# Feed-forward passes of 8, 8, 2 and 4 slices, with the last four slices' gate-up, down-projection and LN2 interleaved by column group

## The chip, the cores and the metric

The kernel runs on all 8 NeuronCores of one Trainium2 chip, as one program per core with its own data: core c takes prompt sequence c (16 meta tokens and 2048 tokens) and 16 of the 128 sample tokens. The weights are the same for all. The cores don't talk to each other. The metric is the device time of the slowest core in microseconds (us). The engines of a core are TensorE (PE in the profile), VectorE (DVE), ScalarE (ACT), GpSimd (POOL) and SyncE (SP); POOL and SP here do little but issue transfers.

## What is computed

One layer of a decoder trunk: an input projection, two recurrent groups (RG-LRU and gated linear attention), an output projection with LayerNorm (LN1), and a SwiGLU feed-forward part with LayerNorm (LN2). The change touches the last part alone:

```
h = _layer_norm(DEEPNORM_ALPHA * h + mix, ln1_g, ln1_b)
ffn = jnp.einsum('btf,fd->btd', jax.nn.silu(jnp.einsum('btd,df->btf', h, wg)) * jnp.einsum('btd,df->btf', h, wu), wd)
h = _layer_norm(DEEPNORM_ALPHA * h + ffn, ln2_g, ln2_b)
```

The model width is 1024, the feed-forward width is 2816 = 22 slices of 128. Each core has 2096 token columns (2064 prompt, 16 empty, 16 sample). The normalized h of LN2 is the output `y_p`, `y_s`.

## The kernel before, in words

The program is written by a small scheduler class (`Sched`): every operation is appended to its engine's list in the order of the Python code, with the keys that it reads and writes; the class turns the keys into semaphore waits. Each engine then runs its own list strictly in that order. A key stands for a whole buffer ("ymT3" is one slice of 2096 columns, "bank5" one PSUM bank of 512 f32 columns), so the order of the Python code is the order of the work.

The feed-forward part, from 749 us of the profiled span to its end, works on five column groups (`NTL`: four of 512 and one of 48) and on seventeen row tiles (`TILES`: sixteen of 128 tokens and one of 48), in three passes over the 22 slices (`FPASS`: 8, 7 and 7). A pass has two halves:

- Gate-up: for each slice and each column group, 8 matmuls for gate and 8 for up (line 910), each group of 8 into one PSUM bank; then Silu of the gate bank on ACT into the buffer `stmp` (line 915), and the product with the up bank on DVE into `ymT` (line 918). `stmp` has two halves and the column group's number modulo 2 chooses one. `hT` holds LN1's output transposed.
- Down-projection: for each row tile, two halves of 512 output columns, one matmul for each slice of the pass (line 937) into a pair of banks, then one DVE addition of the pair onto the residual `big` (line 944). The first pass also adds the LN1 bias by a short matmul (line 933) and scales the residual (line 942).

In the last pass each row tile's addition is followed at once by LN2 of that tile: two `bn_stats` and `bn_aggr` on DVE (lines 324 to 328), a square root on ACT (line 331), reciprocal and a product on DVE (lines 334, 336), the normalization on ACT into `ht` (line 951), gain and bias on DVE (lines 954, 957), and the store to `y_p` on SP's queue.

Banks are taken in rotation by two counters: `nextbank()` gives the gate-up halves one bank each, and `nextpair()` gives the down-projection a pair (0,1), (2,3), (4,5) or (6,7) in turn. By the counters, when the gate-up of the feed-forward part begins, 215 banks have been given out and no pair since line 823. The weights come on POOL's queue (line 144, where every DMA is recorded): `wgu` has two slots of one slice (gate and up) and is filled one slice ahead; `ws` holds the down weights of a whole pass and is refilled after the pass's last down matmul. Two transfers that write the same key follow each other: the second is issued when the first has landed.

Of the kernel before, what the change touches and what calls it, by code (L numbers as in the profile page):

```python
# [166 lines left out]
def build_nc():  # L167
# [37 lines left out]
    with es:  # L205
# [676 lines left out]
        flist = [f0 + fl for (f0, nf) in FPASS for fl in range(nf)]  # L882
        wgu_emitted = [0]

        def emit_wgu_upto(idx):
            while wgu_emitted[0] <= min(idx, NF - 1):
                j = wgu_emitted[0]
                f = flist[j]
                S.dma("pool", wgu_v[:, j % 2, 0, :, :], wg_r[:, :, 128 * f:128 * f + 128], writes=["wgu%d" % (j % 2)])
                S.dma("pool", wgu_v[:, j % 2, 1, :, :], wu_r[:, :, 128 * f:128 * f + 128], writes=["wgu%d" % (j % 2)])  # L890
                wgu_emitted[0] += 1
# [4 lines left out]
        for pi, (f0, nf) in enumerate(FPASS):
            if pi == 1:
                load_gb(1, lnb[2])
            for fl in range(nf):
# [1 line left out]
                slot = fcount % 2
                emit_wgu_upto(fcount + 1)
                fcount += 1
                wk = "wgu%d" % slot
                for n in range(5):
                    n0, N = NTL[n]
                    bg, bu = nextbank(), nextbank()
                    for (g, b) in ((0, bg), (1, bu)):
                        for k in range(8):
                            S.op("pe", lambda e, k=k, g=g, b=b, n0=n0, N=N, slot=slot: e.matmul(  # L910
                                ps[:, b, 0:N], lhsT=wgu_v[:, slot, g, k, :], rhs=hT[:, k, n0:n0 + N],
                                start=(k == 0), stop=(k == 7)),
                                reads=[wk, "hT%d" % k], writes=["bank%d" % b], signal=(k == 7))
                    sp_ = n % 2
                    S.op("act", lambda e, bg=bg, N=N, sp_=sp_: e.activation(out=stmp[:, sp_, 0:N], in_=ps[:, bg, 0:N],  # L915
                                                                           func=AF.Silu),
                         reads=["bank%d" % bg], writes=["stmp%d" % sp_])
                    S.op("dve", lambda e, bu=bu, n0=n0, N=N, fl=fl, sp_=sp_: e.tensor_tensor(  # L918
                        out=ymT[:, fl, n0:n0 + N], in0=stmp[:, sp_, 0:N], in1=ps[:, bu, 0:N], op=ALU.mult),
                        reads=["stmp%d" % sp_, "bank%d" % bu], writes=["ymT%d" % fl])  # L920
            last = (f0 + nf == NF)
            first = (f0 == 0)
            emit_wgu_upto(fcount + 1)
            for i in range(17):
                c0, P = TILES[i]
                par = i % 2
                hi = big[:P, i * 1024:(i + 1) * 1024]
                bk = "big%d" % i
                mb0 = nextpair()
                for half in range(2):  # L930
                    b = mb0 + half
                    if first:
                        S.op("pe", lambda e, half=half, P=P, b=b: e.matmul(
                            ps[0:P, b, :], lhsT=onesb[0:33, 0:P], rhs=hlb[0:33, 1, 512 * half:512 * half + 512],
                            start=True, stop=False), reads=["onesb", "brow1"], writes=["bank%d" % b], signal=False)
                    for fl in range(nf):
                        S.op("pe", lambda e, fl=fl, half=half, c0=c0, P=P, b=b, first=first, nf=nf: e.matmul(  # L937
                            ps[0:P, b, :], lhsT=ymT[:, fl, c0:c0 + P], rhs=ws[:, fl, 512 * half:512 * half + 512],
                            start=(fl == 0 and not first), stop=(fl == nf - 1)),
                            reads=["ws", "ymT%d" % fl], writes=["bank%d" % b], signal=(fl == nf - 1))  # L940
                if first:
                    S.op("dve", lambda e, P=P, hi=hi: e.tensor_tensor(out=hi, in0=hi, in1=gb[:P, 1, :], op=ALU.mult),
                         reads=[bk, "gb1"], writes=[bk])
                S.op("dve", lambda e, mb0=mb0, P=P, hi=hi: e.tensor_tensor(  # L944
                    out=hi.rearrange("p (a c) -> p a c", c=512), in0=hi.rearrange("p (a c) -> p a c", c=512),
                    in1=ps[0:P, mb0:mb0 + 2, :], op=ALU.add),
                    reads=[bk, "bank%d" % mb0, "bank%d" % (mb0 + 1)], writes=[bk])
                if last:
                    hk = "ht%d" % par
                    ln_stats(hi, P, par, rn[:P, par, 0:1], rn[:P, par, 1:2], [bk], "st2_%d" % par)  # L950
                    S.op("act", lambda e, P=P, par=par, hi=hi: e.activation(  # L951
                        out=ht[:P, par, :], in_=hi, func=AF.Identity, scale=rn[:P, par, 0:1], bias=rn[:P, par, 1:2]),
                        reads=[bk, "st2_%dr" % par, "st2_%dn" % par], writes=[hk])
                    S.op("dve", lambda e, P=P, par=par: e.tensor_tensor(out=ht[:P, par, :], in0=ht[:P, par, :],  # L954
                                                                       in1=gb[:P, 0, :], op=ALU.mult),
                         reads=[hk, "gb0"], writes=[hk])
                    S.op("dve", lambda e, P=P, par=par: e.tensor_tensor(out=ht[:P, par, :], in0=ht[:P, par, :],
                                                                       in1=gb[:P, 1, :], op=ALU.add),
                         reads=[hk, "gb1"], writes=[hk])
                    if i == 0:  # L960
                        S.dma("sp", y_p[0:112, :], ht[16:128, par, :], reads=[hk])
                    elif i < 16:
                        S.dma("sp", y_p[128 * i - 16:128 * i + 112, :], ht[:, par, :], reads=[hk])
                    else:
                        S.dma("sp", y_p[2032:2048, :], ht[0:16, par, :], reads=[hk])
                        S.dma("sp", y_s, ht[32:48, par, :], reads=[hk])
# [74 lines left out]
```

How the kernel before makes its waits and increments, by code:

```python
        def run(name, e):  # L135
            for it in self.prog[name]:
                if it[0] == "wait":
                    e.wait_ge(sems[it[1]], it[2])
                elif it[0] == "op":
                    inst = it[1](e)
                    if it[2]:
                        inst.then_inc(sems["c_" + name], 1)
                else:
                    e.dma_start(out=it[1], in_=it[2]).then_inc(sems[it[3]], 16)
```

## Time and profile before

| what | value |
|---|---|
| two timed runs | 1335.91 us and 1448.4 us, median 1392.15 us |
| profiled execution | 1334.76 us, its slowest core's span 1333.1 us (core 3) |
| spans of the eight cores there | 1324.9 to 1333.1 us |
| PE, DVE, ACT, POOL busy | 73%, 42%, 32%, 4% of the span |
| feed-forward part | 749.0 us to 1333.1 us of the span |
| its last down-projection with LN2 | 1190.25 us to 1333.1 us |

How to read it: the busy shares are averages over stages with different limits, so the stages are read one by one. The profile's timeline lists instructions of one engine in order of time, with the idle time before each and what ended it; its windows give each engine's busy time and the granted TensorE clock (1.00 is 2.4 GHz, 0.50 is 1.2 GHz) in a chosen stretch.

### The profile page before, as it was taken

What the parts mean: (1) busy time and instruction counts of PE and PEld (TensorE: products, weight loads), DVE (VectorE), ACT (ScalarE), POOL (GpSimd) and SP (SyncE); (2) the same over time, 40 slices, a digit from 0 to 9 for tenths busy, and PEclk for the clock granted to TensorE, in tenths of its full rate; (3) what the DMA queues carried; (4) which work ended last, traced back from release to release, by engine and by line L of the source; (5) the groups of instructions that cost most, each with busy time, mean ns of one, the idle gap of its engine ahead of it and who ended that gap; (6) DMA issues with size and microseconds to landing.
All of it is one profiled execution on the core that took longest, in us unless ns stands there. A gap on an engine that the chain in (4) does not pass through costs nothing.

```text
span 1333.1 us, 14510 instructions; the slowest of 8 cores (1324.9 to 1333.1 us)
## 1 busy us (share of the span) xinstructions
PE 971.3 (73%) x4650; PEld 457.6 (34%) x4650; DVE 561.3 (42%) x977; ACT 430.6 (32%) x749; POOL 56.9 (4%) x76
## 2 busy tenths in 40 slices
PE   2449641088768986828666699999999999996550
PEld 2334210036226632503223344433444444442120
DVE  5746664222343334215665321255222331226776
ACT  4646777035233524244444311100111001122111
POOL 1100000000000000000001011100011001100000
PEclk9999775588655975558888699999999999998775
DMA  4440000600101000071223644310644115401111
GB/s 103 129 105 1 1 1 0 116 13 1 32 0 34 2 16 17 3 142 48 63 64 55 92 41 40 33 16 0 88 39 41 16 25 63 40 9 62 63 73 58
DMA packets 72595, 58.17 MB, mean 44 GB/s; under 512 B 50020, under 2 KB 59892, under 8 KB 72520
## 3 DMA queue, kind: packets, MB, share of 16 engines
q0 software_dynamic: 54208, 24.84, 15.6%
q1 hardware_dynamic: 18312, 32.39, 8.2%
q8 instruction: 39, 0.64, 0.2%
q14 instruction: 36, 0.29, 0.1%
HBM read 71.24 MB, written 10.82 MB: 62 GB/s over the span
## 4 chain that ended last, share of the span: by engine, by line
PE 53%; DVE 18%; ACT 12%; issue 9%; DMA 7%; DVEq 1%; ACTq 0%; POOL 0%; SPq 0%; POOLq 0%
PE ps L910 24%; PE ps L937 9%; PE ps L394 7%; DMA s_xin<-xp 3%; PE ps L765 3%; PE ps L641 2%; DVE s_bst L324 2%; DMA s_wgu<-w_in 2%; DVE s_bst L326 2%; PE ps L808 2%; DMA s_ws<-w_out 2%; DVE s_hT L387 2%; PE ps L668 2%; ACT s_ht L951 2%; DVE s_ht L954 2%
## 5 line engine op out<-in xcount | busy, mean ns | idle before, releaser
L910 PE MATMUL ps<-s_hT,s_wgu 128*128 128x512 bf16 (+1 forms) x1760 | 316.1, 342 | 0.7 <-DVE s_hT L387 0.7
L937 PE MATMUL ps<-s_ws,s_ymT 128*128 128x512 bf16 (+1 forms) x748 | 184.9, 404 | 37.6 <-DVE s_big L944 37.0
L910 PEld LDWEIGHTS ps<-s_hT,s_wgu 128*128 128x128 bf16 x1760 | 147.5, 98 | 170.0 <-issue 5.4
L915 ACT ACTIVATE s_stmp<-ps 128x512 f32<-128x512 f32 (+1 forms) x110 | 57.2, 520 | 379.5 <-PE ps L910 379.4
L918 DVE TENSOR_TENSOR s_ymT<-s_stmp,ps 128x512 bf16<-128x512 f32 (+1 forms) x110 | 65.0, 591 | 250.2 <-PE ps L910 247.5
L937 PEld LDWEIGHTS ps<-s_ws,s_ymT 128*128 128x128 bf16 (+1 forms) x748 | 73.2, 103 | 139.5 <-issue 71.7
L394 PE MATMUL ps<-s_hT,s_ws 128*128 128x512 bf16 (+1 forms) x480 | 97.8, 368 | 18.7 <-ACT s_big L440 16.2
L944 DVE TENSOR_TENSOR s_big<-s_big,ps 128x1024 f32<-128x1024 f32 (+1 forms) x51 | 62.1, 1218 | 68.2 <-PE ps L937 68.2
L842 PE MATMUL ps<-s_ws,s_ymT 128*128 128x512 bf16 (+1 forms) x272 | 78.0, 438 | 10.0 <-DMA s_ws<-w_out 10.0
L394 PE MATMUL ps<-s_hT,s_wgu 128*128 128x512 bf16 (+3 forms) x200 | 37.5, 349 | 53.5 <-DMA s_wgu<-w_in 53.5
L373 PE MATMUL ps<-s_ident,s_ht 128*128 128x128 f32 (+1 forms) x136 | 32.1, 417 | 59.8 <-ACT s_ht L408 59.8
L331 ACT ACTIVATE s_sd<-s_mv,s_dvec 128x1 f32<-128x1 f32 (+1 forms) x51 | 15.1, 296 | 187.3 <-DVE s_mv L328 187.3
L394 PEld LDWEIGHTS ps<-s_hT,s_ws 128*128 128x128 bf16 x480 | 43.1, 103 | 73.4 <-issue 34.7
L838 PE MATMUL ps<-s_hlb,s_onesb 33*128 33x512 bf16 (+1 forms) x34 | 15.2, 448 | 50.6 <-DVE s_ht L859 35.2
L383 ACT ACTIVATE s_hT<-ps,s_pvec 128x128 bf16<-128x128 f32 (+1 forms) x136 | 49.8, 445 | 0.0
L373 PEld LDWEIGHTS ps<-s_ident,s_ht 128*128 128x128 f32 (+1 forms) x136 | 26.0, 223 | 65.7 <-issue 65.7
L387 DVE TENSOR_SCALAR s_hT<-ps,s_pvec 128x128 bf16<-128x128 f32 (+1 forms) x136 | 45.4, 395 | 2.5 <-PE ps L373 2.2
L842 PEld LDWEIGHTS ps<-s_ws,s_ymT 128*128 128x128 bf16 (+1 forms) x272 | 26.5, 108 | 51.9 <-issue 33.9
L765 PE MATMUL ps<-s_xin,s_ones 128*128 128x512 f32 (+1 forms) x40 | 35.5, 991 | 11.2 <-ACT s_xin L768 11.2
L394 PEld LDWEIGHTS ps<-s_hT,s_wgu 128*128 128x128 bf16 (+1 forms) x200 | 16.9, 97 | 74.3 <-issue 56.0
L774 DVE SCALAR_TENSOR_TENSOR s_ht<-ps,s_pvec,s_xin 128x512 f32<-128x512 f32 (+1 forms) x20 | 13.1, 654 | 68.9 <-ACT s_xin L771 68.9
L850 DVE TENSOR_TENSOR s_ht<-s_ht,s_gb 128x1024 f32<-128x1024 f32 (+1 forms) x17 | 20.8, 1225 | 43.7 <-ACT s_ht L846 43.7
(142 smaller groups left out, 1078.0 us busy)
## 6 DMA issues: line engine op xcount, KB each, us to landing
s_xin<-xp SPq DMA_DIRECT2D x30, 512.0 KB, 3.7
...
s_ws<-w_in POOLq DMA_DIRECT2D x2, 2048.0 KB, 20.5
s_ws<-wd POOLq DMA_DIRECT2D x2, 1792.0 KB, 15.2
...
```

The source lines that it names most:

```text
L324: S.op("dve", lambda e: e.bn_stats(out=bst[:P, par, 0, :], in_=src[:, 0:512]), reads=extra_reads, writes=[kb + "a"])
L373: S.op("pe", lambda e, k=k, kk=kk, b=b: e.transpose(out=ps[:, b, kk * 128:kk * 128 + P], in_=src[:, k * 128:(k + 1) * 128], identity=ident ...
L383: S.op("act", lambda e, srcv=srcv, dstv=dstv, gcol=gcol, bcol=bcol: e.activation(out=dstv, in_=srcv, func=AF.Identity, scale=gcol, bias=bcol),
L387: S.op("dve", lambda e, srcv=srcv, dstv=dstv, gcol=gcol, bcol=bcol: e.tensor_scalar(out=dstv, in0=srcv, scalar1=gcol, scalar2=bcol, op0=AL ...
L394: S.op("pe", lambda e, k=k: e.matmul(ps[0:M, b, 0:N], lhsT=wsrc[:, k, col0:col0 + M], rhs=xT[:, k, n0:n0 + N], start=(k == 0), stop=(k == 7)),
L765: S.op("pe", lambda e, hl=hl: e.matmul(ps[:, RB, 0:N], lhsT=ones[:, :], rhs=sqb[hl][:, 0:N], start=True, stop=True), reads=["ones", "sqb%d ...
L842: S.op("pe", lambda e, k=k, half=half: e.matmul(ps[0:P, mb[half], :], lhsT=ymT[:, k, c0:c0 + P], rhs=ws[:, k, 512 * half:512 * half + 512] ...
L910: S.op("pe", lambda e, k=k, g=g, b=b, n0=n0, N=N, slot=slot: e.matmul(ps[:, b, 0:N], lhsT=wgu_v[:, slot, g, k, :], rhs=hT[:, k, n0:n0 + N] ...
L915: S.op("act", lambda e, bg=bg, N=N, sp_=sp_: e.activation(out=stmp[:, sp_, 0:N], in_=ps[:, bg, 0:N], func=AF.Silu), reads=["bank%d" % bg], ...
L918: S.op("dve", lambda e, bu=bu, n0=n0, N=N, fl=fl, sp_=sp_: e.tensor_tensor(out=ymT[:, fl, n0:n0 + N], in0=stmp[:, sp_, 0:N], in1=ps[:, bu, ...
L937: S.op("pe", lambda e, fl=fl, half=half, c0=c0, P=P, b=b, first=first, nf=nf: e.matmul(ps[0:P, b, :], lhsT=ymT[:, fl, c0:c0 + P], rhs=ws[: ...
L944: S.op("dve", lambda e, mb0=mb0, P=P, hi=hi: e.tensor_tensor(out=hi.rearrange("p (a c) -> p a c", c=512), in0=hi.rearrange("p (a c) -> p a ...
```

## The change

Three passes become three passes of another size and one last stage. The passes take slices 0 to 7, 8 to 15 and 16 to 17 (`FPASS` is now 8, 8, 2), each with its gate-up and its down-projection over all row tiles, without LN2. The last stage takes slices 18 to 21 column group by column group: the gate-up of the four slices for one column group, then for the four row tiles of those columns (one tile for the group of 48) the down-projection over four slices and LN2. The four slices' gate and up weights must lie in SBUF together: two in the slots of `wgu`, two in the upper half of `ws` (new key "ws_hi"), while the lower half ("ws_lo") holds the down weights of pass three and then of the last stage. The bodies of gate-up, down-projection and LN2 are the old ones, moved into functions; all four slices of a column group use the same half of `stmp`, since that still follows the column group's number.

```diff
-FPASS = [(0, 8), (8, 7), (15, 7)]
+FPASS = [(0, 8), (8, 8), (16, 2)]
...
+        wsh = ws[:, 4:8, :].rearrange("p (s g) (k c) -> p s g k c", s=2, g=2, k=8)
+        NSTREAM = 20
...
+        def gateup(fl, n, wsel, wk):
+            n0, N = NTL[n]
+            bg, bu = nextbank(), nextbank()
+            for (g, b) in ((0, bg), (1, bu)):
+                for k in range(8):
+                    S.op("pe", lambda e, k=k, g=g, b=b: e.matmul(
+                        ps[:, b, 0:N], lhsT=wsel(g, k), rhs=hT[:, k, n0:n0 + N],
+                        start=(k == 0), stop=(k == 7)),
+                        reads=[wk, "hT%d" % k], writes=["bank%d" % b], signal=(k == 7))
+            sp_ = n % 2
+            S.op("act", lambda e: e.activation(out=stmp[:, sp_, 0:N], in_=ps[:, bg, 0:N], func=AF.Silu),
+                 reads=["bank%d" % bg], writes=["stmp%d" % sp_])
+            S.op("dve", lambda e: e.tensor_tensor(
+                out=ymT[:, fl, n0:n0 + N], in0=stmp[:, sp_, 0:N], in1=ps[:, bu, 0:N], op=ALU.mult),
+                reads=["stmp%d" % sp_, "bank%d" % bu], writes=["ymT%d" % fl])
...
+        WK = ["ws_lo", "ws_hi"]
...
             for i in range(17):
...
+                down_tile(i, nf, pi == 0, WK if nf > 4 else ["ws_lo"])
+            if pi == 0:
+                S.dma("pool", ws[:, 0:8, :], wd_r[:, 8:16, :], writes=WK)
+            elif pi == 1:
+                S.dma("pool", ws[:, 0:2, :], wd_r[:, 16:18, :], writes=["ws_lo"])
+                for s_ in range(2):
+                    S.dma("pool", wsh[:, s_, 0, :, :], wg_r[:, :, 128 * (20 + s_):128 * (21 + s_)], writes=["ws_hi"])
+                    S.dma("pool", wsh[:, s_, 1, :, :], wu_r[:, :, 128 * (20 + s_):128 * (21 + s_)], writes=["ws_hi"])
+            else:
+                S.dma("pool", ws[:, 0:4, :], wd_r[:, 18:22, :], writes=["ws_lo"])
+        for n in range(5):
+            for fl in range(4):
+                if fl < 2:
+                    gsel = (lambda fl: (lambda g, k: wgu_v[:, fl, g, k, :]))(fl)
+                    wk = "wgu%d" % fl
+                else:
+                    gsel = (lambda fl: (lambda g, k: wsh[:, fl - 2, g, k, :]))(fl)
+                    wk = "ws_hi"
+                gateup(fl, n, gsel, wk)
+            tiles_n = [4 * n + q for q in range(4)] if n < 4 else [16]
+            for i in tiles_n:
+                down_tile(i, 4, False, ["ws_lo"])
+                ln2_tile(i)
```

On PE, the end of the program before: the last slices' gate-up, then one run of down matmuls for seventeen tiles.

```order
L910 MATMUL ps<-s_hT,s_wgu 128x512 x64
L910 MATMUL ps<-s_hT,s_wgu 128x48 x16
L910 MATMUL ps<-s_hT,s_wgu 128x512 x64
L910 MATMUL ps<-s_hT,s_wgu 128x48 x16
L937 MATMUL ps<-s_ws,s_ymT 128x512 x224
L937 MATMUL ps<-s_ws,s_ymT 48x512 x14
```

And now, from the third pass's down-projection on (the lines have new numbers: 898 is gate-up, 921 is down):

```order
L921 MATMUL ps<-s_ws,s_ymT 128x512 x64
L921 MATMUL ps<-s_ws,s_ymT 48x512 x4
L898 MATMUL ps<-s_hT,s_wgu 128x512 x32
L898 MATMUL ps<-s_hT,s_ws 128x512 x32
L921 MATMUL ps<-s_ws,s_ymT 128x512 x32
L898 MATMUL ps<-s_hT,s_wgu 128x512 x32
L898 MATMUL ps<-s_hT,s_ws 128x512 x32
L921 MATMUL ps<-s_ws,s_ymT 128x512 x32
```

A fourth down run (68 matmuls, two slices for each tile) is there, and after it 64 gate-up and 32 down matmuls alternate for each column group of 512.

On DVE, in the last stage, from the end of one column group's last tile (943 and 946 are gain and bias) to the next group's first tile (905 is the product with the up bank, 928 the addition onto the residual):

```order
L943 TENSOR_TENSOR s_ht<-s_ht,s_gb 128x1024
L946 TENSOR_TENSOR s_ht<-s_ht,s_gb 128x1024
L905 TENSOR_TENSOR s_ymT<-s_stmp,ps 128x512 x4
L928 TENSOR_TENSOR s_big<-s_big,ps 128x1024
L324 BN_STATS s_bst<-s_big 128x6
L326 BN_STATS s_bst<-s_big 128x6
```

The four products of a group stand behind all of the LN2 work of the group before it.

On ACT, at the same place, with the semaphores that each operation waits for (903 is Silu, 331 the square root, 940 the normalization):

```order
L940 ACTIVATE s_ht<-s_big,s_rn 128x1024 [waits c_dve,d_sp5]
L903 ACTIVATE s_stmp<-ps 128x512 [waits c_pe]
L903 ACTIVATE s_stmp<-ps 128x512 [waits c_pe,c_act,c_dve] x3
L331 ACTIVATE s_sd<-s_mv,s_dvec 128x1 [waits c_dve]
```

Silu and square root now alternate, and the second to fourth Silu of a group wait for DVE, which still has to read the same half of `stmp`.

## Rows read from the trace of the kernel before

**Rows 1.** The page's head line.

```profile
span 1333.1 us, 14510 instructions; the slowest of 8 cores (1324.9 to 1333.1 us)
```

**Rows 2.** Windows: busy us (x instructions) of each engine, granted clock, DMA.

```profile
core 3: us, PE busy (x) PEld busy (x) DVE busy (x) ACT busy (x) POOL busy (x), PEclk, DMA share, GB/s
1092.00:1192.00 100.00, 100.00 (x563) 46.84 (x562) 21.13 (x36) 18.21 (x35) 9.06 (x11) 1.00 0.39 46
1212.00:1292.00 80.00, 46.34 (x142) 16.55 (x143) 55.32 (x82) 15.37 (x20) 0.00 (x0) 0.78 0.17 70
```

**Rows 3.** Timeline of DVE, gate-up of pass three: start, duration, then idle before.

```profile
1094.44 0.69 DVE L918 TENSOR_TENSOR s_ymT<-s_stmp,ps 128x512 bf16<-128x512 f32 x1 [1.99 <-PE ps L910]
...
1108.66 0.69 DVE L918 TENSOR_TENSOR s_ymT<-s_stmp,ps 128x512 bf16<-128x512 f32 x1 [2.79 <-PE ps L910]
1112.18 0.69 DVE L918 TENSOR_TENSOR s_ymT<-s_stmp,ps 128x512 bf16<-128x512 f32 x1 [2.83 <-PE ps L910]
1115.64 0.69 DVE L918 TENSOR_TENSOR s_ymT<-s_stmp,ps 128x512 bf16<-128x512 f32 x1 [2.77 <-PE ps L910]
```

**Rows 4.** Timeline of DVE, down-projection of pass two (seven slices).

```profile
1045.45 1.22 DVE L944 TENSOR_TENSOR s_big<-s_big,ps 128x1024 f32<-128x1024 f32 x1 [1.80 <-PE ps L937]
1048.47 1.22 DVE L944 TENSOR_TENSOR s_big<-s_big,ps 128x1024 f32<-128x1024 f32 x1 [1.80 <-PE ps L937]
```

**Rows 5.** Timeline of DVE, last down-projection with LN2.

```profile
1190.53 0.99 DVE L918 TENSOR_TENSOR s_ymT<-s_stmp,ps 128x512 bf16<-128x512 f32 x2 [3.12 <-PE ps L910]
1193.67 1.22 DVE L944 TENSOR_TENSOR s_big<-s_big,ps 128x1024 f32<-128x1024 f32 x1 [2.14 <-PE ps L937]
...
1198.36 0.16 DVE L334 RECIPROCAL s_rn<-s_sd 128x1 f32<-128x1 f32 x1 [1.77 <-ACT s_sd L331]
...
1202.03 1.23 DVE L957 TENSOR_TENSOR s_ht<-s_ht,s_gb 128x1024 f32<-128x1024 f32 x1 [0.17 <-DVE s_ht L954]
1203.17 1.22 DVE L944 TENSOR_TENSOR s_big<-s_big,ps 128x1024 f32<-128x1024 f32 x1
...
1210.97 1.22 DVE L944 TENSOR_TENSOR s_big<-s_big,ps 128x1024 f32<-128x1024 f32 x1
...
1214.43 0.16 DVE L334 RECIPROCAL s_rn<-s_sd 128x1 f32<-128x1 f32 x1 [0.55 <-ACT s_sd L331]
...
1218.88 1.21 DVE L944 TENSOR_TENSOR s_big<-s_big,ps 128x1024 f32<-128x1024 f32 x1
...
1321.72 1.21 DVE L944 TENSOR_TENSOR s_big<-s_big,ps 48x1024 f32<-48x1024 f32 x1
```

**Rows 6.** Timeline of ACT, the last Silu and the switch to the square root.

```profile
1188.48 0.60 ACT L915 ACTIVATE s_stmp<-ps 128x512 f32<-128x512 f32 x1 [2.86 <-PE ps L910]
...
1196.67 1.28 ACT L331 ACT_TABLE_LOAD   x1 [6.05 <-DVE s_mv L328]
...
1222.98 1.24 ACT L951 ACTIVATE s_ht<-s_big,s_rn 128x1024 f32<-128x1024 f32 x1 [0.73 <-DVE s_rn L336]
```

**Rows 7.** Timeline of PE, last down-projection: bursts of 14 matmuls for one tile.

```profile
1190.25 18.42 PE L937 MATMUL ps<-s_ws,s_ymT 128*128 128x512 bf16 x84
1212.33 4.76 PE L937 MATMUL ps<-s_ws,s_ymT 128*128 128x512 bf16 x14 [3.67 <-DVE s_big L944]
1220.24 3.18 PE L937 MATMUL ps<-s_ws,s_ymT 128*128 128x512 bf16 x14 [3.15 <-DVE s_big L944]
...
1267.71 6.07 PE L937 MATMUL ps<-s_ws,s_ymT 128*128 128x512 bf16 x14 [3.04 <-DVE s_big L944]
...
1291.44 4.46 PE L937 MATMUL ps<-s_ws,s_ymT 128*48 128x512 bf16 x14 [3.04 <-DVE s_big L944]
```

**Rows 8.** Windows of 2 us there, in which PE idles, starts and recovers.

```profile
1226.00:1228.00 2.00, 0.00 (x0) 0.00 (x0) 2.00 (x2) 0.00 (x0) 0.00 (x0) 0.50 0.09 37
1232.00:1234.00 2.00, 1.52 (x6) 0.43 (x4) 1.67 (x2) 0.13 (x1) 0.00 (x0) 0.84 0.00 0
```

**Rows 9.** DMA issues by line: count, KB each, median us from issue to landing.

```profile
s_ws<-wd POOLq DMA_DIRECT2D x2, 1792.0 KB, 15.2
s_ws<-wd POOLq DMA_DIRECT2D x1, 2048.0 KB, 21.9
```

More of the change, by code:

```diff
@@ L881, in build_nc @@
         load_gb(0, lng[2])
[L882 removed]
+        NSTREAM = 20
         wgu_emitted = [0]
         def emit_wgu_upto(idx):
[L886 to L890, printed above, removed]
[L891 removed]
+            while wgu_emitted[0] <= min(idx, NSTREAM - 1):
+                f = wgu_emitted[0]
+                S.dma("pool", wgu_v[:, f % 2, 0, :, :], wg_r[:, :, 128 * f:128 * f + 128], writes=["wgu%d" % (f % 2)])
+                S.dma("pool", wgu_v[:, f % 2, 1, :, :], wu_r[:, :, 128 * f:128 * f + 128], writes=["wgu%d" % (f % 2)])
+                wgu_emitted[0] += 1
@@ new lines, in down_tile @@
+        def down_tile(i, nf, first, wkeys):
+            c0, P = TILES[i]
+            hi = big[:P, i * 1024:(i + 1) * 1024]
+            bk = "big%d" % i
+            mb0 = nextpair()
+            for half in range(2):
+                b = mb0 + half
+                if first:
+                    S.op("pe", lambda e, half=half, b=b: e.matmul(
+                        ps[0:P, b, :], lhsT=onesb[0:33, 0:P], rhs=hlb[0:33, 1, 512 * half:512 * half + 512],
+                        start=True, stop=False), reads=["onesb", "brow1"], writes=["bank%d" % b], signal=False)
+                for fl in range(nf):
+                    S.op("pe", lambda e, fl=fl, half=half, b=b: e.matmul(
+                        ps[0:P, b, :], lhsT=ymT[:, fl, c0:c0 + P], rhs=ws[:, fl, 512 * half:512 * half + 512],
+                        start=(fl == 0 and not first), stop=(fl == nf - 1)),
+                        reads=wkeys + ["ymT%d" % fl], writes=["bank%d" % b], signal=(fl == nf - 1))
+            if first:
+                S.op("dve", lambda e: e.tensor_tensor(out=hi, in0=hi, in1=gb[:P, 1, :], op=ALU.mult),
+                     reads=[bk, "gb1"], writes=[bk])
+            S.op("dve", lambda e: e.tensor_tensor(
+                out=hi.rearrange("p (a c) -> p a c", c=512), in0=hi.rearrange("p (a c) -> p a c", c=512),
+                in1=ps[0:P, mb0:mb0 + 2, :], op=ALU.add),
+                reads=[bk, "bank%d" % mb0, "bank%d" % (mb0 + 1)], writes=[bk])
@@ new lines, in ln2_tile @@
+        def ln2_tile(i):
+            c0, P = TILES[i]
+            par = i % 2
+            hi = big[:P, i * 1024:(i + 1) * 1024]
+            bk = "big%d" % i
+            hk = "ht%d" % par
+            ln_stats(hi, P, par, rn[:P, par, 0:1], rn[:P, par, 1:2], [bk], "st2_%d" % par)
+            S.op("act", lambda e: e.activation(
+                out=ht[:P, par, :], in_=hi, func=AF.Identity, scale=rn[:P, par, 0:1], bias=rn[:P, par, 1:2]),
+                reads=[bk, "st2_%dr" % par, "st2_%dn" % par], writes=[hk])
+            S.op("dve", lambda e: e.tensor_tensor(out=ht[:P, par, :], in0=ht[:P, par, :],
+                                                  in1=gb[:P, 0, :], op=ALU.mult),
+                 reads=[hk, "gb0"], writes=[hk])
+            S.op("dve", lambda e: e.tensor_tensor(out=ht[:P, par, :], in0=ht[:P, par, :],
+                                                  in1=gb[:P, 1, :], op=ALU.add),
+                 reads=[hk, "gb1"], writes=[hk])
+            if i == 0:
+                S.dma("sp", y_p[0:112, :], ht[16:128, par, :], reads=[hk])
+            elif i < 16:
+                S.dma("sp", y_p[128 * i - 16:128 * i + 112, :], ht[:, par, :], reads=[hk])
+            else:
+                S.dma("sp", y_p[2032:2048, :], ht[0:16, par, :], reads=[hk])
+                S.dma("sp", y_s, ht[32:48, par, :], reads=[hk])
@@ L900, in build_nc @@
                 f = f0 + fl
[L901 to L904, printed above, removed]
+                emit_wgu_upto(f + 1)
+                gsel = (lambda f: (lambda g, k: wgu_v[:, f % 2, g, k, :]))(f)
                 for n in range(5):
[L906 to L920, printed above, removed]
@@ L921, in build_nc @@
-            last = (f0 + nf == NF)
-            first = (f0 == 0)
-            emit_wgu_upto(fcount + 1)
-            for i in range(17):
[L925 to L966, printed above, removed]
```

9 lines of the change are left out of this document (4 added, 5 removed).

## The prediction

> **What bounds the kernel now.** I read the page's head first, for the size of a per cent: the span is 1333.1 us [rows 1], the execution 1334.76 us, so 2% is 26.7 us. That is about what a measurement of this kernel can tell from no change. Next the windows, which show that the feed-forward part has two kinds of stage [rows 2]. In the gate-up stage PE is busy all of the time at the full clock and DVE a fifth of it. In the last stage it is the other way round: DVE works 55 of 80 us, PE 46, at a granted clock of 0.78. Then the DVE timeline, to see what DVE does in the rest of the last stage. One tile's addition follows the last at 1203.17, 1210.97, 1218.88 and the seventeenth at 1321.72 [rows 5]: 118.55 us over 15 steps, 7.90 us a tile. Within a tile DVE stands still only for ACT (0.55 us before the reciprocal, some 1.5 us before the gain). It never waits for PE there, and PE waits for DVE ("DVE s_big L944") [rows 7]. So the last 140 us are one chain in DVE's own order, with PE's work hidden under it. The change wants to put PE-bound gate-up under that chain. The question is what the interleaving adds to the chain itself.
>
> **Unit prices.** One slice of gate-up costs 1108.66 - 1094.44 = 14.22 us, one column group of it 3.46 us for 16 matmuls, so 0.216 us for one of 512 columns [rows 3]; the remaining 14.22 - 4 x 3.46 = 0.4 us is the group of 48. A down tile with seven slices takes 3.02 us, 14 matmuls at that same rate [rows 4].
>
> **What leaves.** Four slices of gate-up leave the PE-bound passes: 4 x 14.22 = 56.9 us.
>
> **What comes, step by step.**
>
> (a) *Pass two has eight down slices instead of seven.* PE sets its pace: 17 x 2 x 0.216 = +7.3 us. Its gate-up slice is counted above.
>
> (b) *A new down pass of two slices.* It needs only 4 matmuls, 0.86 us, for a tile, but still a whole DVE addition of 1.22 us, and additions that need not wait follow each other in 1.14 us (1202.03 to 1203.17) [rows 5]. So DVE sets the pace. Count from the end of gate-up, which is 1190.25 in the trace [rows 7]. The last product ends at 1191.52 [rows 5]; the second matmul needs it now (before, the seventh did). Three matmuls (0.65) and the way from PE to DVE (1190.25 + 14 x 0.216 = 1193.27 to 1193.67, 0.4 us) put the first addition at 1192.7, +2.4 us. The sixteenth ends 15 x 1.14 + 1.22 later, at +20.7.
>
> (c) *The first column group's gate-up has no cover.* The two counters fix its banks: 215 + 18 x 10 = 395 banks are given out, so the four slices take 3-4, 5-6, 7-0 and 1-2, while after 51 pairs the down pairs go 6-7, 0-1, 2-3, 4-5 over four tiles, and the last two tiles of the new pass hold 2-3 and 4-5. Gate-up therefore begins when the sixteenth addition has ended, at +20.9 (0.14 us from addition to matmul: 1210.97 + 1.22 to 1212.33 [rows 5, 7]). 64 x 0.216 = 13.8 us bring it to +34.7; the last product ends at +35.8, and after five down matmuls (1.1) and 0.5 us of handing over, the first LN2 tile's addition starts at +37.4. Before, it started at 1193.67 - 1190.25 = +3.4. So (b) and (c) together cost +34.0 us.
>
> (d) *Three transitions between column groups.* Here lies the disputed price. The same bank numbers come round for each group: its first gate half needs bank 3, freed by the third tile's addition, and its first up half needs bank 4, freed by the *fourth* tile's. So 56 of the 64 gate-up matmuls can only start 1.22 + 0.14 = 1.4 us into the last tile of the group before, of whose 7.9 us 6.5 are then left. They need 12.1 us at the full clock. PE has been idle before, and the rows show what that does: at 1226 to 1228 it idles and the clock granted is 0.50; a burst that began so is still not fully recovered at 1232 to 1234 (0.84) [rows 8]. Of the eleven bursts of 14 matmuls after 1212, three take 3.2 us and eight take 4.5 to 6.1 us instead of 3.0 [rows 7], which is 1.4 to 3.1 us lost, 1.9 in the mean. Counted from the fourth tile's addition: 1.4 + 12.1 + 1.9 = 15.4 us; product three 0.4 + 0.7, then 0.1 + 1.1 for five matmuls and 0.4 to DVE: 18.1 us to the next addition instead of 7.9, so 10.2 us. ACT has meanwhile gone to Silu and must go back to the square root; the reciprocal then waits 1.77 instead of 0.55 us [rows 5], 1.2 us more. A transition costs 11.4 us, three 34.2. (The Silus that wait for `stmp` cost nothing here: three steps of Silu 0.6, product 0.7 and handing over are done while PE still works; without that cover they would cost some 4 us.)
>
> (e) *The last group, of 48 columns.* Its gate-up is 1.5 us of PE and hidden. Behind the sixteenth tile come four short products, three of them after a Silu each (some 2 us together), five matmuls that start slow (2.1), 0.5 us of handing over, and the table again (1.2): +5.9 us.
>
> (f) *Transfers.* The last down weights, 1024 KB, are asked for when the third pass's matmuls end, at about +18.5, and are needed at +35.8, 17 us later. By the bigger rows (1792 KB in 15.2, 2048 KB in 21.9 us) [rows 9] half the size should take 9 to 11 us. The two slices in the upper half of `ws` have the whole third pass, some 49 us. Cost nothing; the cover is (c). Stores are those of before.
>
> **The sum:** -56.9 + 7.3 + 34.0 + 34.2 + 5.9 = +24.5 us; 1334.76 + 24.5 = **1359 us**, 1.8% over. The four slices' 57 us are saved, but only the part under LN2 is really hidden, and a fourth round of additions and three exposed transitions eat it. The profiled execution stands next to the run of 1335.91 us; the median of 1392.15 us is the mean of that run and one at 1448.4. My number is for runs like the former.
>
> **Unknown costs and their ends.** The cold start in (d): nothing (as at 1220.24) to 3.1 us each, so -5.7 to +3.6 us. The pace in (b): 1.14 us, at most a whole 1.22, +1.4 us. The first group's gate-up follows an idle stretch of 2 to 3 us and could start slow too, +1.9. So the forecast's own range is 1351 to 1366 us.
>
> **The rivals.**
>
> *PE stays slow through the last stage (10%).* For it: PE waits some 10 us for the third tile's addition and some 4 for the fourth's. At 6.07 us for 14 matmuls [rows 7], 56 take 24.3 us instead of 14.0, and the five behind them 1.1 more: +11.4 us for each of three transitions, 1393 us, 4% slower. Against it: all but one of those bursts recovered before their 14th matmul, and here 56 follow without a wait. It decides the sign early: from 2.7 us lost in each burst instead of 1.9 the sum passes 2%.
>
> *Gate-up hides whole (8%).* Were the banks free early, a transition would cost the four products (2.5) and the table (1.2), and the last group 2: -56.9 + 7.3 + 34.0 + 11.1 + 2.0 = -2.5 us, 1332 us. Only the bank numbers speak against it, but they are fixed by the program. Even then it is no gain, since (b) and (c) remain.
>
> *The last down weights come late (5%).* Should half the size take the 21.9 us of the whole, they land at +40.5 instead of the +35.8 at which they are needed: +4.7, 1364 us. The sizes speak against it.
>
> *The table switch costs more than the trace of before can show (5%).* There ACT had been idle 6.05 us when its only late load began [rows 6]. If work in flight had to drain first, for as long as the load takes, 1.28 us, four switches back to the square root would add 5.1 us: 1364 us. Against it, ACT is idle before those four as well, since it waits for the statistics; and the switch to Silu falls under PE's 15 us. By the Trainium skill, page "ScalarE: Activation LUTs", section "What ACT_TABLE_LOAD costs", a load of about 1283 ns is followed by a drain of about 1380 ns, some 2.66 us for each switch, and the section "Table sets: the hidden batching unit" advises to batch functions by set, which this change undoes. The load's 1.28 us agrees with that; the extra wait of 1.2 us does not show the drain. By the page's figures the sum would be about 1365 us, an estimate.
>
> **How the numbers follow.** The forecast has 72%, the rivals 10, 8, 5 and 5. 1361.5 us is 2% over: above it lie the first rival, the two at 1364, and a little over a quarter of the forecast (20 of 72), together 40%. Faster by over 2% would need 1308 us, below the second rival's 1332: 3%. The rest, 57%, is within 2%. The forecast's 1351 to 1366 with the two at 1364 holds about three quarters; 1346 to 1372 makes it 8 in 10, and leaves out the first two rivals.
>
> **What would show each step.** Additions of the third pass 1.14 us apart for (b). PE idle until the sixteenth addition, then 64 gate-up matmuls in 14 us, for (c). In (d), at each of three places, some 10 us between the end of the gain and bias of a group's fourth tile and the next addition, PE busy with gate-up in most of it, its first matmuls at a granted clock of 0.50; with the clock at 0.50 throughout, the first rival. For the second rival, all 64 matmuls would be done before the fourth tile's end. A first LN2 addition that DVE and PE wait for with "DMA s_ws<-wd" is the third, a reciprocal that waits over 2.5 us the fourth. I am wrong as a whole if tiles in the last stage take clearly other than 7.9 us, since nothing in the change touches them.

## The result, and the profile after

The changed kernel takes 1361.1 us in the median of 11 runs, the kernel before 1336.84 us in the median of 10; the ratio is 1.0181, with a 95% interval of 1.0163 to 1.0199. It is 1.8% slower. (A disturbed run, in which one die's cores are slow, is left out of ratios and verdicts here, but not of the medians; the 1448.4 us ahead was one.) The forecast was 1359 us. The profiled execution took 1359.76 us, 25.0 us more than the one before, where the sum said 24.5.

Timeline of PE in the changed kernel (start, duration, form and count, idle before and what ended it), from the third pass's down-projection to the second column group's gate-up:

```profile
1141.38 0.38 PE L921 MATMUL ps<-s_ws,s_ymT 128*128 128x512 bf16 x1
...
1161.70 8.75 PE L898 MATMUL ps<-s_hT,s_wgu 128*128 128x512 bf16 x32 [2.37 <-DVE s_big L928]
...
1198.10 3.57 PE L898 MATMUL ps<-s_hT,s_wgu 128*128 128x512 bf16 x8 [13.32 <-DVE s_big L928]
1206.02 7.32 PE L898 MATMUL ps<-s_hT,s_wgu 128*128 128x512 bf16 x24 [4.34 <-DVE s_big L928]
1213.17 7.07 PE L898 MATMUL ps<-s_hT,s_ws 128*128 128x512 bf16 x32
```

The rows at 1198 and 1206 are the point: 8 matmuls of the next group's gate-up wait 13.32 us for a DVE addition (the third tile's), the other 56 wait 4.34 us more, for the fourth's. That is what the bank numbers said. At all three transitions the granted clock is 0.50 in the first 2 us of the 24 matmuls behind the fourth addition.

Timeline of DVE in the same kernel: the third pass's additions, the first LN2 addition, one transition, and the last two tiles' additions:

```profile
1143.37 19.31 DVE L928 TENSOR_TENSOR s_big<-s_big,ps 128x1024 f32<-128x1024 f32 x17 [1.06 <-PE ps L921]
...
1179.71 1.22 DVE L928 TENSOR_TENSOR s_big<-s_big,ps 128x1024 f32<-128x1024 f32 x1 [1.55 <-PE ps L921]
...
1204.66 1.21 DVE L928 TENSOR_TENSOR s_big<-s_big,ps 128x1024 f32<-128x1024 f32 x1
...
1212.56 0.68 DVE L905 TENSOR_TENSOR s_ymT<-s_stmp,ps 128x512 bf16<-128x512 f32 x1
1214.11 0.69 DVE L905 TENSOR_TENSOR s_ymT<-s_stmp,ps 128x512 bf16<-128x512 f32 x1 [0.86 <-ACT s_stmp L903]
1216.89 0.69 DVE L905 TENSOR_TENSOR s_ymT<-s_stmp,ps 128x512 bf16<-128x512 f32 x1 [2.10 <-PE ps L898]
1220.35 0.69 DVE L905 TENSOR_TENSOR s_ymT<-s_stmp,ps 128x512 bf16<-128x512 f32 x1 [2.77 <-PE ps L898]
1222.53 1.22 DVE L928 TENSOR_TENSOR s_big<-s_big,ps 128x1024 f32<-128x1024 f32 x1 [1.49 <-PE ps L921]
...
1227.22 0.16 DVE L334 RECIPROCAL s_rn<-s_sd 128x1 f32<-128x1 f32 x1 [1.77 <-ACT s_sd L331]
...
1333.28 1.21 DVE L928 TENSOR_TENSOR s_big<-s_big,ps 128x1024 f32<-128x1024 f32 x1
1345.97 1.21 DVE L928 TENSOR_TENSOR s_big<-s_big,ps 48x1024 f32<-48x1024 f32 x1 [2.55 <-PE ps L921]
```

From the fourth tile's addition (1204.66) to the next group's first (1222.53) 17.87 us pass, where two tiles' additions lay 7.9 us apart in [rows 5]. Of the four products one waits for a Silu on ACT (0.86 us); the last two wait for PE.

Windows of the same kernel (busy us of each engine, granted clock, DMA): the start of the first group's gate-up and its recovery, the start of the 56 matmuls at the first transition, then the whole last stage, which answers to the second line of [rows 2]:

```profile
1161.70:1164.00 2.30, 2.30 (x7) 0.90 (x8) 0.98 (x1) 0.00 (x0) 0.00 (x0) 0.62 0.47 67
1166.00:1168.00 2.00, 2.00 (x11) 0.94 (x10) 0.69 (x1) 0.00 (x0) 0.00 (x0) 1.00 1.07 196
1206.00:1208.00 2.00, 1.99 (x5) 0.71 (x6) 1.47 (x3) 0.28 (x1) 0.00 (x0) 0.50 0.49 199
1179.70:1346.00 166.30, 86.43 (x384) 35.93 (x382) 96.34 (x145) 42.87 (x56) 0.00 (x0) 0.73 0.13 51
```

Neither engine is busy for 60% of the last stage: each waits for the other in turn, and PE's clock falls in its waits.

The terms, the predicted beside the measured:

| term | predicted | measured | from |
|---|---|---|---|
| four slices leave, (a) comes | -49.6 | -48.9 | end of the last plain gate-up: 1190.25 before, 1141.38 after |
| (b) to the start of the first group's gate-up | 20.9 | 20.3 | 1141.38 to 1161.70 |
| (c) from there to the first LN2 addition, less the 3.4 of before | 13.1 | 14.6 | 1161.70 to 1179.71 |
| (d) three transitions | 34.2 | 33.8 | 17.87, 18.66 and 17.38 less 7.91 each, and 3 x 1.22 for the table |
| (e) last group | 5.9 | 6.0 | 1333.28 to 1345.97, less 7.91, and 1.22 |
| sum | 24.5 | 25.9 | |

The spans differ by 25.1 us. Of the 0.8 us left, 0.4 is the last table wait, which I count in full although the last reciprocal of the kernel before waited 0.92 us too; 0.3 is the step from the first tile to the second, 9.23 us now and 9.50 before.

### The profile page after: what moved, and what is told of

It is laid out like the page before. It is cut to its first block, busy times and chain, and to the rows that moved or that the text cites. A ratio compares the mean times of both kernels' runs of the same rounds, so it can differ in the third digit from the quotient of the medians.

```text
span 1358.2 us, 14525 instructions; the slowest of 8 cores (1350.0 to 1358.2 us)
## 1 busy us (share of the span) xinstructions
PE 972.5 (72%) x4650; PEld 457.4 (34%) x4650; DVE 580.6 (43%) x994; ACT 440.8 (32%) x757; POOL 57.2 (4%) x77
## 3 DMA queue, kind: packets, MB, share of 16 engines
q0 software_dynamic: 54224, 24.84, 15.4%
## 4 chain that ended last, share of the span: by engine, by line
PE 52%; DVE 18%; ACT 13%; issue 9%; DMA 7%; DVEq 1%; ACTq 0%; POOL 0%; SPq 0%; POOLq 0%
PE ps L898 23%; PE ps L921 10%; PE ps L394 6%; DMA s_xin<-xp 3%; PE ps L765 3%; PE ps L641 2%; DVE s_bst L324 2%; DMA s_wgu<-w_in 2%; PE ps L808 2%; DVE s_big L928 2%; DVE s_bst L326 2%; ACT s_big L486 2%; DMA s_ws<-w_out 2%; DVE s_hT L387 2%; PE ps L668 2%
## 5 line engine op out<-in xcount | busy, mean ns | idle before, releaser
L898 PE MATMUL ps<-s_hT,s_wgu 128*128 128x512 bf16 (+1 forms) x1600 | 302.4, 352 | 76.8 <-DVE s_big L928 76.0
L898 PEld LDWEIGHTS ps<-s_hT,s_wgu 128*128 128x128 bf16 x1600 | 137.1, 100 | 243.1 <-issue 101.8
L921 PE MATMUL ps<-s_ws,s_ymT 128*128 128x512 bf16 (+1 forms) x748 | 172.6, 382 | 7.9 <-DVE s_ymT L905 7.0
L928 DVE TENSOR_TENSOR s_big<-s_big,ps 128x1024 f32<-128x1024 f32 (+1 forms) x68 | 81.4, 1217 | 82.0 <-PE ps L921 82.0
L394 PE MATMUL ps<-s_hT,s_ws 128*128 128x512 bf16 (+1 forms) x480 | 98.1, 368 | 18.3 <-ACT s_big L440 15.8
L921 PEld LDWEIGHTS ps<-s_ws,s_ymT 128*128 128x128 bf16 (+1 forms) x748 | 69.9, 98 | 99.3 <-issue 24.5
L842 PE MATMUL ps<-s_ws,s_ymT 128*128 128x512 bf16 (+1 forms) x272 | 77.9, 438 | 9.1 <-DMA s_ws<-w_out 9.1
L842 PEld LDWEIGHTS ps<-s_ws,s_ymT 128*128 128x128 bf16 (+1 forms) x272 | 26.5, 108 | 50.8 <-issue 32.8
L774 DVE SCALAR_TENSOR_TENSOR s_ht<-ps,s_pvec,s_xin 128x512 f32<-128x512 f32 (+1 forms) x20 | 13.1, 654 | 68.9 <-ACT s_xin L771 68.9
```

Source lines behind the costliest of these rows:

```text
L394: S.op("pe", lambda e, k=k: e.matmul(ps[0:M, b, 0:N], lhsT=wsrc[:, k, col0:col0 + M], rhs=xT[:, k, n0:n0 + N], start=(k == 0), stop=(k == 7)),
L842: S.op("pe", lambda e, k=k, half=half: e.matmul(ps[0:P, mb[half], :], lhsT=ymT[:, k, c0:c0 + P], rhs=ws[:, k, 512 * half:512 * half + 512] ...
L898: S.op("pe", lambda e, k=k, g=g, b=b: e.matmul(ps[:, b, 0:N], lhsT=wsel(g, k), rhs=hT[:, k, n0:n0 + N], start=(k == 0), stop=(k == 7)), re ...
L921: S.op("pe", lambda e, fl=fl, half=half, b=b: e.matmul(ps[0:P, b, :], lhsT=ymT[:, fl, c0:c0 + P], rhs=ws[:, fl, 512 * half:512 * half + 51 ...
L928: S.op("dve", lambda e: e.tensor_tensor(out=hi.rearrange("p (a c) -> p a c", c=512), in0=hi.rearrange("p (a c) -> p a c", c=512), in1=ps[0 ...
```

## The experiments

My theory: a round of DVE additions and three transitions, set by bank numbers, eat what the interleaving hides. Its rivals at this point: that something other than banks holds PE back; that the Silus waiting for `stmp` set the transition; that the interleaving itself, not the passes, costs. Four runs change one thing each (banks, `stmp`, the passes, the third down pass), two combine them, two change the chain that bounds both kernels, and the last has everything.

**Other banks in the last stage** (`e_banks`).

```diff
-            bg, bu = nextbank(), nextbank()
+            bg, bu = bk2 if bk2 else (nextbank(), nextbank())
...
-                gateup(fl, n, gsel, wk)
+                gateup(fl, n, gsel, wk, ((6, 7), (0, 1), (2, 3), (4, 5))[fl])
...
-                down_tile(i, 4, False, ["ws_lo"])
+                down_tile(i, 4, False, ["ws_lo"], 2 + 2 * (i % 2))
```

> The changed kernel with other bank numbers in its last stage only: the four slices' gate-up takes banks 6-7, 0-1, 2-3, 4-5, and the row tiles of a group take 2-3 and 4-5 in turn, so that two of the four slices of the next group need no bank of this group's tiles. My theory (bank numbers let 56 of 64 gate-up matmuls start only at the group's fourth addition): a transition falls from 11.2 us to 8 or 9, and the first group starts some 2 to 4 us earlier, because tiles 13 and 14 of the third pass free its first banks: in all -9 to -13 us, about 1350 us. Rival (something else than the banks holds PE back, or PE stays slow): no change, 1361 us.

Measured 1351.4 us, ratio 1.0082 (1.0052 to 1.0111). PE's rows, then DVE's, of this kernel: the first group's gate-up, the second's first half and its last slice; then the first LN2 addition and the first transition.

```profile
1160.59 7.07 PE L898 MATMUL ps<-s_hT,s_wgu 128*128 128x512 bf16 x32
...
1190.80 7.12 PE L898 MATMUL ps<-s_hT,s_wgu 128*128 128x512 bf16 x32
...
1203.15 3.61 PE L898 MATMUL ps<-s_hT,s_ws 128*128 128x512 bf16 x16 [1.77 <-DVE s_big L928]
```

```profile
1176.85 1.22 DVE L928 TENSOR_TENSOR s_big<-s_big,ps 128x1024 f32<-128x1024 f32 x1 [1.49 <-PE ps L921]
...
1201.79 1.22 DVE L928 TENSOR_TENSOR s_big<-s_big,ps 128x1024 f32<-128x1024 f32 x1
...
1211.25 0.69 DVE L905 TENSOR_TENSOR s_ymT<-s_stmp,ps 128x512 bf16<-128x512 f32 x1 [0.86 <-ACT s_stmp L903]
...
1217.58 1.22 DVE L928 TENSOR_TENSOR s_big<-s_big,ps 128x1024 f32<-128x1024 f32 x1 [2.54 <-PE ps L921]
```

PE has one slice left after the fourth addition instead of three and a half, and a transition is 15.8 us instead of 18.0 (1201.79 to 1217.58). What waits now is the products, the second to the fourth 0.86 us each for a Silu (the first of these is shown): the `stmp` chain, uncovered. The first group starts without an idle stretch and takes 7.07 us for its first 32 matmuls instead of 8.75, and the first LN2 addition comes 34.3 us after the third pass's gate-up, 4.0 earlier. 4.0 + 3 x 2.2 = 10.6 us against 9.7 measured: the banks were it, in the first group (where the slow start went with them) and at the transitions.

**Another half of `stmp`** (`e_stmp`).

```diff
-            sp_ = n % 2
+            sp_ = (fl if inter[0] else n) % 2
```

> The changed kernel with the half of stmp chosen by the slice instead of the column group in the last stage, so that a Silu need not wait for the product before it. My theory (PE's late gate-up covers that chain): within 1.5 us of the changed kernel, 1361 us. Rival (the chain Silu, product, Silu sets the transition): three waits of some 0.9 us less at each of three transitions, -8 us, 1353 us.

Measured 1360.8 us, ratio 1.0136 (1.009 to 1.0182). DVE's transition of this kernel:

```profile
1204.37 1.21 DVE L930 TENSOR_TENSOR s_big<-s_big,ps 128x1024 f32<-128x1024 f32 x1
...
1212.28 1.43 DVE L907 TENSOR_TENSOR s_ymT<-s_stmp,ps 128x512 bf16<-128x512 f32 x2
...
1219.92 0.69 DVE L907 TENSOR_TENSOR s_ymT<-s_stmp,ps 128x512 bf16<-128x512 f32 x1 [2.76 <-PE ps L900]
1222.11 1.22 DVE L930 TENSOR_TENSOR s_big<-s_big,ps 128x1024 f32<-128x1024 f32 x1 [1.49 <-PE ps L923]
```

The first two products now follow at once, and the fourth waits for PE as before: 17.74 us instead of 17.87. A wait removed in front of a later wait gains next to nothing.

**Both** (`e_both`), the two diffs above together.

> The changed kernel with both edits in its last stage: the bank numbers of the run on banks and the half of stmp chosen by the slice. My theory (with PE's work out of the way, the chain Silu, product, Silu is what is left, 1.55 us a step in the run on banks, where two products alone take 0.7): the transition falls by some 2.2 us more, about 1344 us, still not faster than the kernel before, because the third down pass and the uncovered first group remain. Rival (the stmp half never matters, as in its own run): 1351 us, as with the banks alone.

Measured 1341.4 us, ratio 1.0034 (1.0023 to 1.0046): 10 us below the banks alone, of which the profiled executions show 7.4 (spans of 1349.0 and 1341.6 us). DVE's transition of this kernel:

```profile
1202.48 1.22 DVE L930 TENSOR_TENSOR s_big<-s_big,ps 128x1024 f32<-128x1024 f32 x1
...
1210.40 1.28 DVE L907 TENSOR_TENSOR s_ymT<-s_stmp,ps 128x512 bf16<-128x512 f32 x2
1211.94 1.29 DVE L907 TENSOR_TENSOR s_ymT<-s_stmp,ps 128x512 bf16<-128x512 f32 x2 [0.26 <-ACT s_stmp L905]
...
1215.77 1.22 DVE L930 TENSOR_TENSOR s_big<-s_big,ps 128x1024 f32<-128x1024 f32 x1 [2.55 <-PE ps L923]
```

13.3 us: the same edit that was worth nothing alone now takes 2.5 us from each transition (the prediction had put the Silus' price without cover at some 4). With gate-up wholly under LN2, the kernel is still not faster than before, as the prediction's second rival had it. Its price, 1332 us, had the products but not the wait for the matmuls behind them, 2.55 us here.

**The passes alone** (`e_passes`): the kernel before, with one line changed.

```diff
-FPASS = [(0, 8), (8, 7), (15, 7)]
+FPASS = [(0, 8), (8, 8), (16, 2), (18, 4)]
```

> The kernel before with passes of 8, 8, 2 and 4 slices and nothing interleaved: the last pass of four slices does gate-up for all columns, then down-projection and LN2. It leaves out only the interleaving. My theory (the passes cost 7.3 us for the eighth down slice and some 20 us for a down pass that DVE's additions set, the interleaving itself gains only 2 to 4 us): 1337 + 27 = 1364 us, 1 to 6 us above the changed kernel. Rival (the third pass's additions are mostly hidden, and the interleaving is what costs): 1344 us.

Measured 1364.9 us, ratio 1.0179 (1.0135 to 1.0222). The passes cost all that the change lost. By the times the interleaving gained 4 us (1364.9 to 1361.1; spans of 1363.0 and 1358.2 us); the two ratios, 1.0179 and 1.0181, do not tell the kernels apart. PE's row of this kernel after the third down pass, where gate-up waits as it did in the change and starts at 1162.96, 20.3 us after the third pass's gate-up:

```profile
1162.96 58.71 PE L910 MATMUL ps<-s_hT,s_wgu 128*128 128x512 bf16 x320 [2.37 <-DVE s_big L944]
```

**Without the third down pass** (`e_nothird`): slices 16 and 17 stay in two free slots of `ymT`.

```diff
-FPASS = [(0, 8), (8, 8), (16, 2)]
+FPASS = [(0, 8), (8, 8)]
...
-                S.dma("pool", ws[:, 0:2, :], wd_r[:, 16:18, :], writes=["ws_lo"])
+                S.dma("pool", ws[:, 0:6, :], wd_r[:, 16:22, :], writes=WK)
...
+        for fl in range(2):
+            f = 16 + fl
...
+                gateup(fl, n, gsel, "wgu%d" % (f % 2))
...
-                down_tile(i, 4, False, ["ws_lo"])
+                down_tile(i, 6, False, WK)
```

> The changed kernel without its third down pass: slices 16 and 17 stay in two free slots of ymT, the last stage's down-projection takes six slices instead of four, and slices 20 and 21 have their gate and up weights in the input buffer xin, free by then. The last stage takes them first. The bank numbers of the last stage are as in the changed kernel. My theory (the third pass costs 20 us on the path): -20, -2 for a first group that no longer starts slow, and up to +1 us at each of four places where the tile's first addition waits for nine matmuls instead of five: about 1343 us. Rival (the third pass is hidden behind the loading of weights or PE's other work): 1361 us.

Measured 1351.5 us, ratio 1.0078 (1.0043 to 1.0113): 10 us gained, not 18. PE's rows of this kernel in the first group, and DVE's first LN2 addition and first transition:

```profile
1144.71 8.75 PE L898 MATMUL ps<-s_hT,s_xin 128*128 128x512 bf16 x32 [3.14 <-DMA s_xin<-wu]
...
1157.59 3.61 PE L898 MATMUL ps<-s_hT,s_wgu 128*128 128x512 bf16 x16 [0.67 <-DMA s_wgu<-wu]
```

```profile
1164.35 1.22 DVE L928 TENSOR_TENSOR s_big<-s_big,ps 128x1024 f32<-128x1024 f32 x1 [2.36 <-PE ps L921]
...
1189.29 1.22 DVE L928 TENSOR_TENSOR s_big<-s_big,ps 128x1024 f32<-128x1024 f32 x1
...
1208.92 1.22 DVE L928 TENSOR_TENSOR s_big<-s_big,ps 128x1024 f32<-128x1024 f32 x1 [2.36 <-PE ps L921]
```

The first LN2 addition came 15.4 us earlier (1164.35), not 22: without the third pass nothing covers the transfers (3.14 and 0.67 us of waiting), and behind the wait the slow start is back. Each transition grew by 1.5 us in the mean (19.6 is the first): 0.9 because nine matmuls instead of five stand behind the last product, so that the addition waits 2.36 us for PE instead of 1.49, and the rest because gate-up's first 24 matmuls took longer than in the change (8.2, 8.1 and 7.9 us). Where I removed a cost, I removed its cover too.

**The same mended, with both edits** (`e_nothird_both`): `xin` is loaded during the first down pass, and of a tile's down matmuls only the two that need the last product stand behind it.

```diff
+            if pi == 0:
+                for s_ in range(2):
+                    S.dma("pool", wsh[:, s_, 0, :, :], wg_r[:, :, 128 * (20 + s_):128 * (21 + s_)], writes=["xin0", "xin1"])
...
+                od = [0, 1, 4, 5, 2, 3]
+                for half, fl in [(h, f) for h in range(2) for f in od[:-1]] + [(0, od[-1]), (1, od[-1])]:
```

> No third down pass (slices 16 and 17 stay in ymT, six down slices in the last stage), bank numbers and stmp as in the run with both edits, and three things that went wrong in the first run without the third pass mended: slices 20 and 21 are loaded into xin during the first down pass, and of a tile's twelve down matmuls only the two that need the last product come behind it. My theory (passes cost what interleaving gains): 14 to 16 us below the run with both edits, about 1330 us, 0.5% faster than the kernel before. Rival (the third pass's time comes back elsewhere, as more than a third of it did in the first run): 1338 us or more.

Measured 1330.9 us, ratio 0.9956 (0.9935 to 0.9977): 10.5 us below the run with both edits, not 14 to 16. PE's rows of the run with both edits around the third pass, then PE's wait in the first group and DVE's first transition of this one:

```profile
1143.21 0.38 PE L923 MATMUL ps<-s_ws,s_ymT 128*128 128x512 bf16 x1
...
1161.27 7.07 PE L900 MATMUL ps<-s_hT,s_wgu 128*128 128x512 bf16 x32
```

```profile
1152.65 3.61 PE L900 MATMUL ps<-s_hT,s_wgu 128*128 128x512 bf16 x16 [1.03 <-DMA s_wgu<-wu]
```

```profile
1183.91 1.21 DVE L939 TENSOR_TENSOR s_big<-s_big,ps 128x1024 f32<-128x1024 f32 x1
...
1198.72 1.22 DVE L939 TENSOR_TENSOR s_big<-s_big,ps 128x1024 f32<-128x1024 f32 x1 [4.07 <-PE ps L920]
```

The third pass took 18.1 us there (1143.21 to 1161.27), and they are gone. But 1.6 come back in the first group, most of it a wait for a transfer (1.03), and with six down slices behind LN2 the three transitions take 14.8, 14.0 and 14.8 us instead of 13.3 and the last group 1.2 more, since the addition now waits for more matmuls (4.07 us, where it was 2.55): 11.5 us are left. So the change's idea is worth 0.4% in this form, with its costs taken out one by one; DVE's chain stays the bound.

**LN2 reordered in the kernel before** (`b_skew`).

```diff
-                    ln_stats(hi, P, par, rn[:P, par, 0:1], rn[:P, par, 1:2], [bk], "st2_%d" % par)
...
+            ln2_a(i)
+            if i > 0:
+                ln2_c(i - 1)
+            ln2_b(i)
```

`ln2_a` is statistics and square root, `ln2_b` reciprocal, product and normalization, `ln2_c` gain, bias and store.

> The kernel before with its three passes, and only the order of LN2 changed: gain, bias and store of tile i-1 stand behind the statistics of tile i on DVE, so that ACT's square root and normalization run under them. My theory (the last 140 us are one DVE chain that stands still 2 us of each tile's 7.9 for ACT): a tile takes 5.9 to 6.0 us, -31 to -34 us, about 1305 us. Rival (PE, slow behind its idle stretches, then becomes the bound at 4.5 to 6.1 us a tile): 6.2 us or more a tile, 1311 us or more.

Measured 1300.2 us, ratio 0.9726 (0.9707 to 0.9745). DVE's rows of this kernel, two tiles' additions, then PE's bursts:

```profile
1216.75 1.21 DVE L1000 TENSOR_TENSOR s_big<-s_big,ps 128x1024 f32<-128x1024 f32 x1
...
1222.42 1.21 DVE L1000 TENSOR_TENSOR s_big<-s_big,ps 128x1024 f32<-128x1024 f32 x1
```

```profile
1223.78 3.18 PE L993 MATMUL ps<-s_ws,s_ymT 128*128 128x512 bf16 x14 [2.49 <-DVE s_big L1000]
1229.45 4.87 PE L993 MATMUL ps<-s_ws,s_ymT 128*128 128x512 bf16 x14 [2.49 <-DVE s_big L1000]
1235.12 3.18 PE L993 MATMUL ps<-s_ws,s_ymT 128*128 128x512 bf16 x14 [0.80 <-DVE s_big L1000]
```

A tile takes 5.67 us instead of 7.91, less than the 5.9 to 6.0 expected: none of DVE's rows in between has an idle time in front, so it no longer stands still, and PE, at most 4.87 us a tile, stays under it.

**The same with passes of 7, 7 and 8** (`b_skew_last8`).

```diff
-FPASS = [(0, 8), (8, 7), (15, 7)]
+FPASS = [(0, 7), (7, 7), (14, 8)]
```

> As the run with LN2 reordered, with passes of 7, 7 and 8 slices instead of 8, 7 and 7: one down slice more is under LN2 and one less in the second pass's PE-bound down-projection (17 x 2 x 0.216 us = 7.3 us by the eighth slice's price in the prediction). My theory: 5 to 7 us below that run, about 1299 us. Rival (16 matmuls at the slow clock take 6.9 us, more than the tile's 5.9, and PE becomes the bound): no gain, 1305 us or more.

Measured 1294.6 us, ratio 0.9679 (0.966 to 0.9698): 5.6 us. PE's slow bursts of 16 matmuls are 5.30 us there, still under 5.67. This is the simple version that beats both kernels.

**Everything together** (`a_skew_78`): passes of 7 and 7, four slices kept in `ymT`, four interleaved, with the edits above and LN2 reordered.

> The changed kernel's idea with all edits together: passes of 7 and 7 slices, gate-up of slices 14 to 17 for all columns, then slices 18 to 21 interleaved by column group with a down-projection over eight slices and the reordered LN2; banks, stmp, loading and the order of the down matmuls as in the run without a third pass. My theory (with LN2's waits for ACT filled, DVE has some 26 us of work for a column group and PE some 28, so both are nearly always busy): about 1291 us, 2 to 4 us below the three passes of 7, 7 and 8 with LN2 reordered (1295 us). Rival (the alternation costs handovers and slow starts of PE that plain passes don't have): 1300 us or more.

Measured 1292.95 us, ratio 0.9655 (0.9614 to 0.9695); its interval overlaps that of the run before, and the two ran on different chips, so whether interleaving still gains anything is not settled. Windows from the start of the first group's gate-up to the last group's, first of this kernel, then of the changed kernel:

```profile
1131.70:1260.00 128.30, 117.03 (x551) 51.56 (x547) 83.15 (x129) 38.68 (x51) 1.75 (x2) 0.96 0.17 53
```

```profile
1161.70:1334.60 172.90, 98.08 (x392) 40.19 (x392) 95.00 (x139) 41.60 (x53) 0.00 (x0) 0.77 0.15 49
```

PE is busy 91% of the time at 0.96 of the clock, where it was 57% at 0.77 in the changed kernel. The overlap the change was made for is there, but only with all these edits; and the transitions still take 16.2, 17.2 and 14.5 us where a tile takes 5.67.

## Why the prediction was right, and where it was wrong

The mechanism and the sum held. Of the five terms, four came within 1 us of their price, and all but one of the signs that the prediction named were in the trace: additions of the third pass 1.13 us apart (17 in 19.31 us; 1.14 was predicted), PE idle until the sixteenth, gate-up waiting for the third and the fourth addition of the group before, 10 us to the next addition with the first matmuls at 0.50, tiles of 7.9 us. The one that was not there is the 64 matmuls in 14 us, below. That the sum came within 0.6 us of the spans' difference is partly luck: the measured terms add up to 25.9. The runs took the causes away: banks -10 us, `stmp` 0 alone and -10 behind the banks, the third pass -10 with its cover gone and -10.5 when most of that was mended, since part of its 18 us came back at the transitions.

Two things failed.

*The reading of the number.* The step is the prediction's first: "2% is 26.7 us. That is about what a measurement of this kernel can tell from no change." With the runs on record it tells a tenth of that: the interval reaches 0.18 points, some 2.4 us, to either side. A sum of +24.5 us, with its own range of 1351 to 1366 us wholly above the 1336 us of before, was a forecast of a slower kernel. I called it likeliest within 2%, and gave 57% to that, because I put the line at the width of a verdict and not at the scatter of the runs. The chances of the rivals that reach 1364 us hung on that line too, and none of them came. The lower end of the range does not follow either: the terms named for it (-5.7 us) give 1353.5, not 1351.

*The size of (c).* I priced the first group's gate-up at the full clock, 13.8 us, and kept a slow start only as an end of the range. It took 15.5 (1161.70 to 1177.20): it follows 2.37 us of idle, the clock granted is 0.62 in its first 2.3 us and 1.00 four microseconds after its start, and in the run on banks, without that idle stretch, the same 32 matmuls take 7.07 us instead of 8.75. By the Trainium skill, page "TensorE: Matmul & The Clock Gate", section "HAM oscillation — how this bites in real kernels", a kernel whose short bursts of matmuls wait for data in between starts every burst slow. The trace agrees at all four groups of 512 (8.75 us for the first 32 matmuls of one, 3.5 to 3.6 us for the first 8 of the other three, where full speed is 7.07 and 1.73), but not everywhere: in [rows 7] three of eleven bursts behind a wait for DVE took 3.18 us, full speed.

Of the rivals, *PE stays slow* did not come: the first 24 matmuls after the fourth addition took 7.3, 8.1 and 6.8 us, and the 32 behind them 7.07 each time, full speed. *The table switch costs more* did not come either. ACT's rows of the changed kernel at the first transition:

```profile
1208.75 1.24 ACT L940 ACTIVATE s_ht<-s_big,s_rn 128x1024 f32<-128x1024 f32 x1 [0.74 <-DVE s_rn L336]
1210.01 1.28 ACT L903 ACT_TABLE_LOAD   x1
1211.30 0.60 ACT L903 ACTIVATE s_stmp<-ps 128x512 f32<-128x512 f32 x1
...
1225.53 1.28 ACT L331 ACT_TABLE_LOAD   x1 [6.21 <-DVE s_mv L328]
```

The load towards Silu begins 0.02 us after the normalization ends, and still nothing but 1.28 us stands ahead of the Silu; the reciprocals wait 1.77 us at all four switches back. The Trainium skill, page "ScalarE: Activation LUTs", section "What ACT_TABLE_LOAD costs", adds a drain to the load; it shows in neither place. *The down weights come late* did not come: the 1024 KB were asked for at 1159.88 us, landed 9.7 us later, and no matmul waits for them.
